# A hybrid decoder block: TensorE's loop over the 32 experts written out

**Trace summary.** How to read it: one execution, slowest core, us unless ns; L and a number is a source line. 1 busy time by engine, 2 the same in 40 slices (tenths; PEclk the granted TensorE clock), 3 DMA queues, 4 the chain that set the end, 5 groups by cost and what they waited for, 6 DMA issues and landing times.

```text
span 1585.8 us, 31267 instructions
## 1 busy us (share of the span) xinstructions
PE 1536.8 (97%) x13039; PEld 806.9 (51%) x13040; DVE 511.7 (32%) x941; ACT 247.1 (16%) x509; POOL 311.4 (20%) x449
## 2 busy tenths in 40 slices
PE   7999999999999999999999999999999999999993
PEld 4655555665445533355556656655565344433331
DVE  4104555242435442233224222422242223222322
ACT  4213434233422100001000100010001000100001
POOL 2000002341100202122212221221222122221111
PEclk9999999999999999999999999999999999999996
DMA  8121130521261699999999999999999999999985
GB/s 237 27 67 41 40 80 27 170 79 30 66 263 53 252 393 400 410 415 414 409 411 415 415 408 412 415 414 408 411 415 416 406 413 416 414 409 409 417 338 176
DMA packets 108446, 468.17 MB, mean 295 GB/s; under 512 B 29591, under 2 KB 71615, under 8 KB 83794
## 3 DMA queue, kind: packets, MB, share of 16 engines
q1 hardware_dynamic: 94610, 446.55, 70.0%
q0 software_dynamic: 13792, 21.00, 6.0%
HBM read 452.41 MB, written 19.29 MB: 297 GB/s over the span
## 4 chain that ended last, share of the span: by engine, by line
PE 80%; DMA 15%; DVE 2%; issue 1%; ACT 1%; DVEq 0%; PEld 0%; SPq 0%; POOL 0%; ACTq 0%; PEldq 0%; POOLq 0%
PE ps L1625 34%; DMA ring<-in_expert_w 14%; PE ps L1220 12%; PE ps L1643 11%; PE ps L1367 7%; PE ps L1647 5%; PE ps L1557 4%; PE ps L1352 2%; PE ps L1329 2%; PE ps L1339 1%; ACT mixT L1023 1%; PE ps L1507 0%; PE ps L1619 0%; PE ps L1531 0%; PE ps L1229 0%
## 5 line engine op out<-in xcount | busy, mean ns | idle before, releaser
L1625 PE MATMUL ps<-ring,oT_fox 128*32 128x512 f32 x6144 | 673.3, 594 | 3.1 <-DMA ring<-in_expert_w 3.1
L1625 PEld LDWEIGHTS ps<-ring,oT_fox 128*32 128x32 f32 x6144 | 314.1, 110 | 339.5 <-issue 164.2
L1643 PE MATMUL ps<-ring,hT 128*32 128x512 f32 x2048 | 298.7, 596 | 3.2 <-DMA ring<-in_expert_w 3.2
L2183 DVE TENSOR_TENSOR mixT<-ps,mask 128x768 f32<-128x768 f32 x64 | 61.0, 952 | 679.4 <-PE ps L1625 679.4
L1647 PE MATMUL ps<-ring,hT 128*32 128x256 f32 x2048 | 190.3, 381 | 0.0
L1647 PEld LDWEIGHTS ps<-ring,hT 128*32 128x32 f32 x2048 | 105.9, 110 | 115.1 <-issue 64.1
L1367 PE MATMUL ps<-hT,ring 128*128 128x512 f32 x304 | 137.0, 597 | 0.0
L1147 ACT ACTIVATE mixT<-mixT 128x768 f32<-128x768 f32 x32 | 27.0, 845 | 616.8 <-DVE mixT L2187 578.6
L1643 PEld LDWEIGHTS ps<-ring,hT 128*32 128x32 f32 x2048 | 90.9, 110 | 37.7 <-DMA ring<-in_expert_w 3.6
L843 POOL DMA_INDIRECT oT_nsa<-table,pc x93 | 99.9, 1074 | 47.4 <-POOL pc L838 28.0
L1220 PE MATMUL ps<-hT,ring 128*128 128x512 f32 x208 | 90.4, 594 | 0.2 <-ACT hT L953 0.2
(11 more groups left out here) (303 smaller groups left out, 1150.2 us busy)
## 6 DMA issues: line engine op xcount, KB each, us to landing
ring<-in_expert_w SPq DMA_DIRECT2D x192, 2048.0 KB
ring<-in_w_in SPq DMA_DIRECT2D x28, 512.0 KB, 4.7
ring<-in_w_out SPq DMA_DIRECT2D x8, 512.0 KB, 8.5
ring<-in_w_in SPq DMA_DIRECT2D x1, 2144.0 KB, 12.5
xs<-in_x SPq DMA_DIRECT2D x4, 512.0 KB, 5.1
ring<-in_w_in SPq DMA_DIRECT2D x8, 256.0 KB, 3.6
ring<-in_w_proj_nsa SPq DMA_DIRECT2D x16, 128.0 KB, 3.0
ring<-in_w_proj_fox SPq DMA_DIRECT2D x8, 256.0 KB, 3.2
```

What stands on the lines that cost most here:

```text
L1625: ins = pe.matmul(wide(ps[TG * j:TG * j + TG, g, :]), xT[b][:, g, c, :], up_slab(c, j), start=(c == 0), stop=(c == NK - 1), tile_position= ...
L1643: pe.matmul(ps[TG * q:TG * q + TG, 4, :], gT[b][:, q // 2, c, :], ring[:, NK + j, at:at + 512], start=False, stop=(c == NK - 1), tile_posi ...
L2183: return dve.tensor_tensor(to, half, b_up[:, 256 * n:256 * n + 256].unsqueeze(1).broadcast_to([P, NG, 256]), ALU.add)
```

**Starting point.**

- median of 3 runs: 1586.25 us (1584.65 to 1587.25)
- the profiled execution: 1587.47 us
- its span in the profile: 1585.8 us
- TensorE busy, matmuls: 1536.8 us (97%), 13039 of them
- TensorE busy, weight loads: 806.9 us (51%), 13040 of them
- instruction DMA queues, whole span: 31 packets, 0.51 MB and 13 packets, 0.11 MB

**Computes.**

```python
logits = xt @ router_w + router_b
top_v, top_i = lax.top_k(logits, 4)
gate = jax.nn.softmax(top_v, axis=-1)
# every expert e, on the tokens that chose it:
hc = xb @ w1[e] + b1[e]                  # w1[e]: 1024 x 2048
gt = jnp.minimum(hc[:, :1024], 7.0)
up = jnp.clip(hc[:, 1024:], -7.0, 7.0)
glu = gt * jax.nn.sigmoid(1.702 * gt)
y = ((up + 1.0) * glu) @ w2[e] + b2[e]   # w2[e]: 1024 x 1024
# out[token] += gate * y, then a residual and a final rms_norm
```

**Patch.** One straight list of 32 experts on TensorE.

```diff
             keep_clock(2)
-            expert(0, 0, False)
-            expert(1, 1, True)
-            expert(2, 0, True)
-            with pe.Fori(0, (E - 4) // 2) as i:
-                expert(2 * i + 3, 1, True)
-                expert(2 * i + 4, 0, True)
-            expert(E - 1, 1, True)
+            for e in range(E):
+                expert(e, e % 2, e > 0)
             second(E - 1, 1)
```

**Outcome.** Slower: a run takes 0.71% more time than it did.

The kernel with the 32 experts written out takes 1596.39 us (median of 6 runs, 1594.34 to 1600.23) against 1585.55 us before, in runs of the same session: 10.8 us more by the medians. The ratio is 1.0071 with a 95% interval of 1.0057 to 1.0086, which makes 11.3 us (9.0 to 13.6). The profiled execution spans 1594.4 us against 1585.8.

The account below looks back on a forecast made before the run. The prediction took weight loads to bound the stage's end: 57 to 66 code packets at 0.64 us on one DMA engine, 36 to 42 us, less some 5, gave 1586 + 34 = 1620 us, range 1587 to 1632 us.

Parts of the forecast that it names:

- a turn of the loop costs no time that could be won: Expert stage, 700 to 800 us: TensorE is busy 100.00 of 100 us across the loop's turns, so removing them gains nothing.
- the loads set the time by the end of the stage: Late expert stage: TensorE falls to 98.94 us busy because it waits for weights, with DMA at 411 to 412 GB/s.
- 57 to 66 packets of code are added: TensorE's code: 26 experts more in the program, 17,300 records, fetched in packets of about 16 KB, about 1 MB.
- TensorE does not starve for code: Written-out experts: straight code keeps TensorE full, as read from 100.00 us busy at 600 to 700 us.
- all packets fall to one DMA engine: Weight loads wait for the engine fetching code: 0.64 us a packet, 36 to 42 us; held likelier than the even spread.
- a spread over all 16: Code fetches shared evenly by all DMA engines: 1 MB at 412 GB/s costs 2.5 us, giving 1589 us; held less likely.
- some 5 us come off: Deduction from the 36 to 42 us, since the engine with the packets need not be the one that is last now.

**Why the prediction was wrong.**

The prediction was 1620 us, 34 us slower, as the likeliest case; measured were 10.8 us. The main cause of the measured outcome is the one it named: the code of the written-out experts is fetched by DMA, 99 packets of 16 KB instead of 31, in a stage whose end is set by the weight loads, and these fetches and loads compete. The proof is a pair of kernels that load 1 MB less of weights per expert, so that the loads no longer set the pace: with the loop 1577.64 us, written out 1577.24 us, while the same packets still came.

Point by point:

- That a turn of the loop costs no time that could be won: right. In the pair with fewer weights every expert from the third on takes 31.47 us, in the loop and out of it.
- That the loads set the time by the end of the stage: right. TensorE falls behind its own pace from the expert that starts at 1221 us on before, and from the one at about 1000 us on after. The last expert starts 10.4 us later than before.
- That 57 to 66 packets of code are added: nearly right, 68.
- That TensorE does not starve for code: right. It is busy 100.00 of 100 us from 700 to 800 us, in straight code. The prediction took 600 to 700 us of the kernel before as written-out experts; only the stretch up to 623 us is, and the rest is the first turn of the loop, whose code was being fetched too. The reading holds all the same.
- That all packets fall to one DMA engine, so that each delays the stage by 0.64 us, 36 to 42 us in all, and that this is likelier than a spread over all 16: this is the step that failed. The price per packet was 0.17 us with everything written out (11.3 us by the ratio, 68 packets; interval 0.13 to 0.20) and 0.16 us with 17 experts written out ahead of a loop for the rest (5.9 us, 36 packets; interval 0.10 to 0.23). That is a quarter of the price on one engine, and four times the 0.04 us of an even spread over 16, which had given 1589 us. Neither of the two cases was right. The landings of the weight loads, 16 for each load of 2 MB, point to eight of 16 engines sharing the packets: late in the stage the mean of the eight later ones lies about 12 us behind that of the eight earlier ones, where the kernel before has about 4. And a packet of code lasts longer in the trace than one of weights: 0.99 us (median) against 0.61 us for the same 16,384 bytes. If it holds its engine for all of that time, which no run shows, one eighth of 0.99 us is 0.12 us, an estimate that explains most of the price.
- That some 5 us come off, since the engine with the packets need not be the one that is last: not borne out. The two kernels, with 68 and with 36 packets more, come to the same price only with nothing taken off; with 5 us taken off it would be 0.24 and 0.30 us. The intervals leave room for a smaller term.

The Trainium skill says in "Runtime: NRT & Kernel Launch", section "Instruction fetch mechanics", that each sequencer fetches its code by a DMA queue of its own, in 16 KiB blocks; the trace agrees, with packets of 16,384 bytes in a queue that holds nothing else. The Trainium skill's "DMA: Bandwidth & Descriptors", section "Queues, rings and completion order", describes a queue as a row over 16 engines with one ring on each. Had the prediction weighed a queue as a row and not as one engine, it could have set a third case between its two. No run here shows which rings of that row the fetches use.

The same section of the Trainium skill's "Runtime: NRT & Kernel Launch" says that kernels prefer full unrolling where possible, because a taken branch can force a fetch. Here the loop of two experts a turn shows no such stall, and writing it out made the kernel slower. With four experts a turn the stall is there: 5.2 us at 749 us, and 1624.86 us for the kernel. That section of the Trainium skill gives the store for TensorE's code as 128 KiB, or 2048 instructions. Two experts (about 1,330 records) stayed in it and four (about 2,660) did not, which agrees.

What stays open: whether a packet costs more than those 0.12 us, and if so why, and which engines the fetches use. Neither was tried by a run of its own.

**What to carry to other kernels.**

Code that is fetched is DMA traffic: before a loop is written out in a stage that streams from HBM, ask whether the loads or the engine set the pace there. With DMA slack it costs nothing and, if the loop's turn is already free, brings nothing; where the loads are the limit, here every 16 KB of new code cost about 0.16 us. A loop that stays must fit as a whole into what the engine keeps of its code: here two experts a turn cost nothing at the turn, and four cost 7.6 us at each jump back.

**What the runs showed of the hardware.**

A DMA stage can be behind for a long time before an engine feels it. Before the change the loads needed 32.2 us per expert against TensorE's 31.47 (expert 2, which starts at 592 us, is the first of full length), yet TensorE kept its own pace until 1221 us, 20 experts later, because the lead of the loads covered 15 us. All that time the DMA share read 1.02, as it did later, when TensorE waited; with 1 MB less per expert it read 1.00. The share alone doesn't say who is waiting for whom.

A jump back in TensorE's program by four experts (about 2,660 records) took 5.2 us before the next matmul could start, and over the first 5 us of matmuls behind it (755 to 760 us) the granted clock was 0.50 (1.2 GHz). The 192 matmuls of that expert's first product took 23.24 us instead of 20.60. The second cost is half as large as the first, and a theory that counts only packets and waits leaves it out.
